# Two more weight slots, turned places in the expert tiles, and halved final products in a decoder block

### What does this kernel compute?

```python
def hier_moe(h, w_grp, b_grp, w_exp, b_exp, w_gate, w_up, w_down):
    ...
    p_e, e_idx = lax.top_k(jax.nn.softmax(logit_e, axis=-1), TOPK_EXP)
    gate = p_g * p_e / jnp.sum(p_e, axis=-1, keepdims=True)
    eid = (grp[:, None] * EXP_PER_GROUP + e_idx).reshape(-1)
    order = jnp.argsort(eid)
    tok = order // TOPK_EXP
    xs = t[tok]
    sizes = jnp.bincount(eid, length=N_EXPERTS).astype(jnp.int32)
    a = lax.ragged_dot(xs, w_gate, sizes)
    u = lax.ragged_dot(xs, w_up, sizes)
    y = lax.ragged_dot(jax.nn.silu(a) * u, w_down, sizes)
    y = y * gate.reshape(-1)[order][:, None].astype(y.dtype)
    return jax.ops.segment_sum(y, tok, num_segments=n).reshape(b, s, d)
...
    x = x + hier_moe(rmsnorm(x, g_norm2[l]), ...)
    return rmsnorm(x, g_final)
```

### Which lines change?

The ring has 23 slots: memory of the working area is laid out anew so that two more chunks fit. Chunk 20 is issued with those from 16 on, chunk 21 once the table's products are done (`table_ps`), and chunk 22 after `slots_ready`. The load of g_final, which ScalarE issued after `table_ps`, is issued by SyncE behind the last weights, into a slot that no chunk needs any more. A place in a tile is (place + 5 x tile) mod 64. The final products go in halves of 1024 columns, each stored by itself, with the next block's mean between the halves; ScalarE takes a square root ahead of the final squares, and the squares' scratch output lies elsewhere.

```diff
--- before.py
+++ after.py
@@ -58,6 +58,7 @@
 LEVELS = 7
 NO_ROW = 60000
 N_TABLE = TILES + 1
+TURN = 5
 
 
 RING = 0
@@ -204,11 +205,11 @@
         MOE = U + 12288
         xg, xgT = at(MOE, HALF), at(MOE + HALF, 8, 2, R)
         yb = at(MOE + 2 * HALF, HALF)
-        act_e, act_all = at(MOE + 3 * HALF, D_EXP), at(MOE + 3 * HALF + D_EXP, D_EXP)
-        act_h, actT = act_all[0:R], at(MOE + 4 * HALF, 4, R)
-        square = at(MOE + 2 * HALF, 4, T)
-        gfb = at(WORK, D)
+        act_e, act_all = at(TAB + 3 * P + T, D_EXP), at(TAB + 3 * P + T + D_EXP, D_EXP)
+        act_h, actT = act_all[0:R], at(TAB + P, 4, R)
+        square = at(MOE + 3 * HALF, 4, T)
         yfin = [at(U + t * D, D) for t in range(NT)]
+        fin_square = [x1[:, 1, :], x1[:, 2, :], x1[:, 3, :], at(RING, D)]
 
         def slot_in_mem(start):
             return mem[:, start:start + E_CHUNK]
@@ -223,8 +224,11 @@
         ring_slots = [slot_in_mem(RING + i * E_CHUNK) for i in range(2)]
         x1_slots = [slot_in_mem(YATT + i * E_CHUNK) for i in range(4)]
         e_ring = u_slots + [s for i in range(4) for s in (high_slots[i], low_slots[i])] + ring_slots + split_slots + \
-            x1_slots + [slot_in_mem(WORK + E_CHUNK)]
+            x1_slots + [slot_in_mem(MOE + 3 * HALF), slot_in_mem(WORK), slot_in_mem(WORK + E_CHUNK)]
         E_SLOTS = len(e_ring)
+        LAST_USES = N_EXP * E_CHUNKS - E_SLOTS
+        gfb = e_ring[LAST_USES % E_SLOTS]
+        assert E_CHUNKS <= LAST_USES % E_SLOTS and E_CHUNK == D
 
 
         w_loaded = [sem(f"w_loaded{s}") for s in range(SLOTS)]
@@ -299,17 +303,18 @@
         extra, upto, base, delta = route(N_EXP), route(N_EXP), route(N_EXP), route(N_EXP)
         pos = route(NT, N_EXP)
         slot = route(2, NT)
+        route_c = route(4 * 32 + R + N_TABLE + 8 + 2 * NT * 3 + 1 + 36)
         assert cur[0] <= WORK + 4096
         cur = [WORK]
         in_slot, in_tile = route(2 * NT, R), route(2 * NT, N_TABLE)
         worth = route(2 * NT, 3, N_TABLE)
         assert cur[0] <= WORK + 2048
-        cur = [TAB + 3 * P + T]
+        cur = [TAB + 3 * P]
         posp, over_k = route(2, NT, N_EXP), route(N_EXP, T // R - 1)
-        assert cur[0] <= TAB + 11 * P + T
-        cur = [MOE + 4 * HALF + 4 * R]
-        route_c = route(4 * 32 + R + N_TABLE + 8 + 2 * NT * 3 + 1 + 36)
+        assert cur[0] <= TAB + 3 * P + T
+        cur = [MOE + 3 * HALF + E_CHUNK]
         slot_u, n_u, s_u = route(2 * NT).bitcast(U32), route(2 * NT).bitcast(U32), route(2 * NT).bitcast(U32)
+        turned_u = route(2 * NT).bitcast(U32)
         n_f, s_f = route(2 * NT), route(2 * NT)
         table = route(N_TABLE, 3)
         gather_u, scatter_u = route(1).bitcast(U32), route(1).bitcast(U32)
@@ -429,15 +434,19 @@
             sp.wait_ge(x1_stored, 16 * NT)
             sp.wait_ge(sum_stored, 16 * (NT - 1))
             sp.wait_ge(yb_sent, 16)
-            for n in range(16, 20):
+            for n in range(16, 21):
                 load_ahead(n)
+            sp.wait_ge(table_ps, 1)
+            load_ahead(21)
             sp.wait_ge(slots_ready, 1)
-            load_ahead(20)
+            load_ahead(22)
 
             for n in range(E_SLOTS, N_EXP * E_CHUNKS):
                 tile, c = (n - E_SLOTS) // E_CHUNKS, (n - E_SLOTS) % E_CHUNKS
                 sp.wait_ge(e_done, tile * E_STEPS + (c // 2 if c < E_IN else c - E_IN // 2) + 1)
                 load_expert(n // E_CHUNKS, n % E_CHUNKS, n % E_SLOTS)
+            sp.wait_ge(e_done, LAST_USES // E_CHUNKS * E_STEPS + E_STEPS)
+            sp.dma_start(gfb, g_final.partition_broadcast(P)).then_inc(gf_loaded, 16)
             over = sp.value_load(ctrl_u[0:1, 0:1], min_val=0, max_val=TILES - OVER)
             with sp.If(over > 0):
                 with sp.Fori(0, TILES - OVER) as i:
@@ -454,9 +463,11 @@
                 sp.dma_start(yfin[t], sum_d[2 * P * t:2 * P * (t + 1), :].rearrange("(p c) d -> p (c d)", c=2)) \
                     .then_inc(yfin_loaded[t], 16)
             for t in range(NT):
-                sp.wait_ge(fin_dve, t + 1)
-                sp.dma_start(out[0, t * P:(t + 1) * P, :], yfin[t]).then_inc(out_stored, 16)
-            sp.wait_ge(out_stored, 16 * NT)
+                for half in range(2):
+                    cols = slice(half * HALF, (half + 1) * HALF)
+                    sp.wait_ge(fin_dve, 2 * t + half + 1)
+                    sp.dma_start(out[0, t * P:(t + 1) * P, cols], yfin[t][:, cols]).then_inc(out_stored, 16)
+            sp.wait_ge(out_stored, 16 * 2 * NT)
 
 
         @block.gpsimd
@@ -1174,8 +1185,6 @@
                                      accum_out=gsum[:, t:t + 1]).then_inc(route_exp, 1)
             act.wait_ge(route_arg, 2)
             nc.scalar.activation(diff, diff, ACT.Exp).then_inc(route_exp, 1)
-            act.wait_ge(table_ps, 1)
-            act.dma_start(gfb, g_final.partition_broadcast(P)).then_inc(gf_loaded, 16)
 
             def expert_tile(tile):
 
@@ -1196,9 +1205,10 @@
             with act.If(over > 0):
                 with act.Fori(0, TILES - OVER) as i:
                     expert_tile(i + OVER)
+            nc.scalar.activation(mean, mean, ACT.Sqrt)
             for t in range(NT):
                 act.wait_ge(yfin_loaded[t], 16)
-                nc.scalar.activation(x1[:, t, :], yfin[t], ACT.Square, accum_out=fsum[:, t:t + 1]) \
+                nc.scalar.activation(fin_square[t], yfin[t], ACT.Square, accum_out=fsum[:, t:t + 1]) \
                     .then_inc(squared, 1)
                 act.wait_ge(fin_mean, t + 1)
                 nc.scalar.activation(fmean[:, t:t + 1], fmean[:, t:t + 1], ACT.Sqrt).then_inc(fin_act, 1)
@@ -1595,9 +1605,11 @@
             then(V.tensor_tensor(posp, pick, pos.unsqueeze(1).to_broadcast([P, 2, NT, N_EXP]), ALU.mult))
             then(V.tensor_reduce(slot, posp, AX.X, ALU.add))
             then(V.tensor_copy(slot_u.rearrange("p (c t) -> p c t", c=2), slot))
-            V.tensor_scalar(n_u, slot_u, 6, None, ALU.logical_shift_right)
-            then(V.tensor_scalar(s_u, slot_u, R - 1, None, ALU.bitwise_and))
-            V.tensor_copy(n_f, n_u)
+            then(V.tensor_scalar(n_u, slot_u, 6, None, ALU.logical_shift_right))
+            then(V.tensor_copy(n_f, n_u))
+            then(V.scalar_tensor_tensor(out=turned_u, in0=n_f, scalar=float(TURN),
+                                        in1=slot.rearrange("p c t -> p (c t)"), op0=ALU.mult, op1=ALU.add))
+            then(V.tensor_scalar(s_u, turned_u, R - 1, None, ALU.bitwise_and))
             then(V.tensor_copy(s_f, s_u))
             V.tensor_tensor(in_slot, iota_slot.unsqueeze(1).to_broadcast([P, 2 * NT, R]),
                             s_f.unsqueeze(2).to_broadcast([P, 2 * NT, R]), ALU.is_equal)
@@ -1651,14 +1663,21 @@
 
 
             dve.wait_ge(gf_loaded, 16)
-            for t in range(NT):
+            def final_mean(t):
                 dve.wait_ge(squared, 4 + 4 * NT + t + 1)
                 V.tensor_scalar(fmean[:, t:t + 1], fsum[:, t:t + 1], 1.0 / D, EPS, ALU.mult, ALU.add) \
                     .then_inc(fin_mean, 1)
+
+            final_mean(0)
+            for t in range(NT):
                 dve.wait_ge(fin_act, t + 1)
                 then(V.reciprocal(fmean[:, t:t + 1], fmean[:, t:t + 1]))
-                V.scalar_tensor_tensor(out=yfin[t], in0=yfin[t], scalar=fmean[:, t:t + 1], in1=gfb,
-                                       op0=ALU.mult, op1=ALU.mult).then_inc(fin_dve, 1)
+                for half in range(2):
+                    cols = slice(half * HALF, (half + 1) * HALF)
+                    V.scalar_tensor_tensor(out=yfin[t][:, cols], in0=yfin[t][:, cols], scalar=fmean[:, t:t + 1],
+                                           in1=gfb[:, cols], op0=ALU.mult, op1=ALU.mult).then_inc(fin_dve, 1)
+                    if half == 0 and t + 1 < NT:
+                        final_mean(t + 1)
 
 
 INPUTS = ["x", "w_in", "w_uq", "w_qidx", "w_pa", "w_pb", "w_o", "w_grp", "b_grp",
```

### What does the profiler show before the change?

The page is one execution under the profiler, slowest core; times in us unless marked ns, Lnnn a source line. Parts: engine busy times, 40 slices in busy tenths (PEclk is TensorE's granted clock), DMA queues, the critical chain, the costliest instruction groups (busy, mean ns, idle before and its releaser), DMA issues.

```text
span 2626.5 us, 25087 instructions
## 1 busy us (share of the span) xinstructions
PE 2256.5 (86%) x9986; PEld 1446.2 (55%) x9986; DVE 846.0 (32%) x1448; ACT 572.1 (22%) x828; POOL 301.6 (11%) x519
## 2 busy tenths in 40 slices
PE   6999889999899998989999987987777777777774
PEld 5746667787777887777887763322232222222221
DVE  3356556323555235666343232100001000000002
ACT  4202443323233233233132220110000000000002
POOL 0031000000442004420000000111111111111110
PEclk9999999999999999999999997999999999999997
DMA  4222222233223332124544568999999999999996
GB/s 168 70 65 80 73 65 80 73 96 96 81 59 97 94 96 88 57 80 162 183 160 128 184 237 331 416 412 414 415 414 414 413 412 413 413 411 409 406 406 237
DMA packets 138861, 584.94 MB, mean 223 GB/s; under 512 B 20144, under 2 KB 22320, under 8 KB 84864
## 3 DMA queue, kind: packets, MB, share of 16 engines
q1 hardware_dynamic: 116288, 525.51, 52.4%
q10 hardware_dynamic: 12432, 38.22, 3.8%
q0 software_dynamic: 10032, 19.66, 2.8%
HBM read 560.78 MB, written 39.85 MB: 229 GB/s over the span
## 4 chain that ended last, share of the span: by engine, by line
PE 54%; DMA 31%; DVE 7%; ACT 3%; issue 2%; SPq 2%; POOL 1%; ACTq 0%; POOLq 0%; DVEq 0%
PE bank L594 30%; DMA mem<-w_up 18%; DMA streamed<-w_up 10%; PE bank L615 10%; PE bank L811 6%; PE bank L719 2%; DMA mem<-x_rows,mem 2%; SPq L404 2%; ACT parts L934 1%; DVE parts L1233 1%; PE bank L766 1%; PE bank L705 1%; DMA mem<-x 1%; PE bank L770 1%; DVE mem L1412 1%
## 5 line engine op out<-in xcount | busy, mean ns | idle before, releaser
L594 PE MATMUL bank<-parts 128*128 128x512 f32 x3648 | 869.1, 398 | 20.3 <-ACT mem L1065 6.3
L594 PEld LDWEIGHTS bank<-parts 128*128 128x128 f32 x3648 | 695.0, 192 | 174.5 <-issue 10.4
L811 PE MATMUL bank<-mem 128*64 128x512 f32 (+1 forms) x840 | 396.0, 621 | 111.9 <-DMA mem<-w_up 76.2
L1233 DVE TENSOR_TENSOR parts<-mem,parts 128x1024 fp32r<-128x1024 f32 (+1 forms) x208 | 260.5, 1254 | 686.6 <-ACT parts L934 684.9
L811 PE MATMUL bank<-streamed,mem 128*64 128x512 f32 x728 | 344.4, 621 | 83.9 <-DMA streamed<-w_up 63.7
L934 ACT ACTIVATE parts<-mem 128x1024 fp32r<-128x1024 f32 (+1 forms) x208 | 218.2, 1050 | 834.7 <-PE bank L594 518.9
L812 PE MATMUL bank<-mem 128*64 128x512 f32 (+1 forms) x840 | 392.4, 616 | 0.0
L812 PE MATMUL bank<-streamed,mem 128*64 128x512 f32 x728 | 350.6, 630 | 0.0
L811 PEld LDWEIGHTS bank<-mem 128*64 128x64 f32 x840 | 115.5, 145 | 361.2 <-issue 344.5
L615 PE MATMUL bank<-parts 128*128 128x512 f32 x1152 | 265.2, 391 | 3.3 <-DVE parts L1233 3.3
L811 PEld LDWEIGHTS bank<-streamed,mem 128*64 128x64 f32 x728 | 98.6, 143 | 300.9 <-issue 289.9
(11 more groups left out here) (237 smaller groups left out, 1780.2 us busy)
## 6 DMA issues: line engine op xcount, KB each, us to landing
mem<-w_gate SPq DMA_DIRECT2D x69, 1024.0 KB, 28.5
mem<-w_up SPq DMA_DIRECT2D x69, 1024.0 KB, 29.0
mem<-w_in SPq DMA_DIRECT2D x136, 512.0 KB, 3.6
streamed<-w_down SPq DMA_DIRECT2D x64, 1024.0 KB, 29.6
mem<-w_down SPq DMA_DIRECT2D x64, 1024.0 KB, 29.3
streamed<-w_gate SPq DMA_DIRECT2D x59, 1024.0 KB, 28.3
streamed<-w_up SPq DMA_DIRECT2D x59, 1024.0 KB, 29.1
mem<-w_o SPq DMA_DIRECT2D x32, 512.0 KB, 3.7
```

Source lines behind the costliest of these rows:

```text
L594: last = nc.tensor.matmul(banks[bank + f][:, :], lhsT=ww[:, kk, f * P:(f + 1) * P], rhs=xx[:, k, :], start=k == 0 and i == 0, stop=k == CK ...
L811: nc.tensor.matmul(bank[0:R, :], lhsT=weights[0], rhs=first, start=k == 0, stop=k == ks - 1)
L1233: V.tensor_tensor(low, at(RING + n % SLOTS * CHUNK, width), high.bitcast(F32), ALU.subtract) \
```

### What were the times without the change?

| | us |
|---|---|
| median of 3 runs (lowest, highest) | 2629.82 (2627.95, 2631.56) |
| the profiled execution: its own time | 2628.41 |
| its span | 2626.5 |
| TensorE busy | 2256.5 (86%) |
| VectorE busy | 846.0 (32%) |
| ScalarE busy | 572.1 (22%) |

### Faster or slower?

Faster: a run takes 0.75% less time than it did.

The changed kernel takes 2608.6 us (median of 6 runs, 2607.28 to 2610.3) against 2627.94 us of the kernel before in the same runs: a ratio of 0.9925, 95% interval 0.9915 to 0.9935, or 19.3 us less. The profiled span went from 2626.5 to 2607.1 us, 19.4 us less. TensorE's busy time stayed (2256.5 to 2254.0 us), and so did its granted clock over the span (0.957 to 0.959).

What follows compares the result with a forecast made beforehand. Weights were taken to bound the kernel, with 16 DMA engines full at about 413 GB/s from about 1610 us. 2629.8 less 3 (start), 10 (balance) and 2 (end) gave 2614.8, predicted as 2615 us, 8 in 10 between 2606 and 2626.

Steps and rivals of the forecast that it cites:

- the balance: DMA engines up to the weights' end: turning places by five spreads the surplus gather and scatter rows over all engines, 10 us.
- The start: 1600 to 1610 us, engines 0.09 busy: two chunks issued earlier and g_final's broadcast moved, up to 5.1 us, 3 after give-back.
- a later first gather: At the experts' start: first gather shares engines with one chunk more, vector chain has more steps; 2 us given back.
- The final stage: After the last product: Sqrt table load of 1.28 us leaves the chain, last product and store go in halves; 2 us.
- The prediction's rival: DMA engines: rows are not dealt by place, only 5 us remain, about 2625 us; no chance of its own given.
- the 29.88 us: Last w_up chunk's transfer near the weights' end, given as a sign that TensorE waits for the full DMA engines.

### Why was the prediction right, and where its terms were off?

The prediction was 2615 us, a gain of 15 us, and the measured gain is 19.3 us (2627.94 to 2608.6 us). Its main cause held; all three terms of its sum were mis-sized.

**The main cause: the turn evens out the DMA engines.** The stretch is bound by the weights' transfers, at about 413 GB/s over 16 engines, and a chunk counts as landed only when its slowest part is done. Each tile of 64 places was filled from place 0, so the gathers and scatters gave the same engines more rows, tile after tile, and these fell behind. From the first to the last of a weight chunk's sixteen landings (one per engine, as I read them) it was 2.6 us in the stretch from 1600 to 1700 us and 21.1 us from 2000 to 2100; with the turn it was 2.2 and 5.9 us. The last w_up chunk landed 19.05 us earlier (2563.35 against 2582.40 us), and the last expert, whose Silu needs it, was done 18.9 us earlier. In the kernel before, the mean share of the engines sank through 0.86, 0.39, 0.22, 0.16 and 0.06 per 5 us from 2570 us on; with the turn it is 0.80, 0.38, 0.02.

With the turn alone put into the kernel before, it took 2613.73 us against 2630.19; with the turn alone taken out of the changed kernel, it took 2622.44 us, and its span grew by 13.5 us (2607.1 to 2620.6). That the dealing of rows is the way it works, and not a change of places as such, is shown by two other turns: by 32 places per tile the kernel took 2621.95 us, as without any, and by 16 places 2616.61 us, between the two. That is the order of the busiest engine's surplus, counted from the routing with places dealt out in runs of four with a period of 32: 46 rows over the mean with no turn and with a turn by 32, 24 with 16, 5 with 5. The spans were 2620.6, 2621.1, 2614.7 and 2607.1 us.

By the Trainium skill's page DMA: Bandwidth & Descriptors, section on the descriptor swizzle, a transfer over 128 partitions goes to engine 8 x (partition / 64) + (partition / 4) mod 8; the four turns agree with it for these indirect transfers, and dealing modulo 16 (no gain from 16) or in blocks of eight (most of the gain from 32) do not. The period of 32 is what these runs show. The run of four they do not show by themselves: dealt in runs of two over all 16 engines, with the same period, the surplus would be 28, 4, 15 and 28 rows with no turn, 5, 16 and 32, which is the same order.

**The size of this term.** The prediction gave the balance 10 us, as an estimate by eye from the shape of the tail. It measured 13.5 us by the spans with the change's other parts in place. Alone on the kernel before it measured 15.3 us (2626.5 to 2611.2), of which 1.9 us were gained before the control words were ready, where the turn does nothing but lengthen the vector work; I take these for scatter between executions. A better estimate could be had from the routing: the surplus falls by 41 rows (46 to 5), a row is 4,096 bytes gathered and 4,096 bytes added, and one engine's sixteenth of 413 GB/s is 25.8 GB/s, so 0.32 us per row and 13 us.

The part that the prediction left out is not in the tail. Without the turn the sixteen landings moved apart until they were some 21 us apart, at about 2000 us, and no further: as I read it, the light engines had then finished all that the ring had given them and waited for the heavy ones. From 1650 to 2550 us the kernel before moved 370.51 MB and the changed one 372.34; without the turn the changed one moved 370.49. The 1.8 MB are an estimate of 4.4 us at 413 GB/s. The balance is not complete either: with the turn by five the landings were still 9.5 us apart from 2400 us on, which a surplus of 5 rows does not explain, and the cause of that stays open.

**The start: 5 us, not 3.** The prediction took two chunks of 2.54 us and gave back 2 us for a later first gather. That step failed. The gather was issued 1.0 us later (1591.26 against 1590.23 us), but its rows reached TensorE 0.5 us earlier (1599.37 against 1599.86). In the five kernels without the broadcast of g_final at the start, this took 8.1 to 8.3 us from the issue; in the three with it, 8.8 to 9.6 us. The broadcast moves as much as a chunk; whether its absence alone made the difference was not tried. The control words were ready 0.5 us earlier too (1608.76 against 1609.24 us), so nothing had to be given back: with the old ring and the old start alone put back, the span was 5.1 us longer, as much as two chunks, and the kernel took 2614.89 us.

**The final stage: half a microsecond at most, not 2 us.** The prediction took the Sqrt table load of 1.28 us off the chain and counted a half product and a half store less behind the last product. The load did leave the chain, as read. But the stage loads four blocks of 1,048,576 bytes and stores as many, 8.4 MB, which is 20 us at 420 GB/s, and from the first load's issue at 2583.64 us to the end were 23.5 us, where it had been 23.9. The squares came to wait for their loads: the fourth block's load landed at 2596.70 us, 3.3 us after the third where it had been 2.5, as the first stores, now earlier, share the engines with it. So the fourth square started only 0.95 us sooner after the first than before, and the two half products took 2.48 us where the whole one took 2.35. The last half store ended 4.4 us after its product (2602.7 to 2607.1), no sooner than the whole one before (4.3 us, 2622.2 to 2626.5). With the old final stage put back the kernel took 2608.97 us, with a span of 2607.1 us like the changed kernel's.

So by the spans the sum is 13.5 + 5.1 + 0 = 18.6 of 19.4 us; 0.8 us is unassigned, within the scatter of single profiled executions. The prediction's rival, that rows are not dealt by place and only 5 us remain, is refuted as a cause by the turns; its 5 us are somewhat low for what is left without the turn, which is 5.9 us by the spans and 7.8 by the medians (a ratio of 0.9970, 0.9959 to 0.9981).

One reading of the prediction needs care: the 29.88 us that it gave for TensorE's wait are the last w_up chunk's time from issue to landing. TensorE's own idle time ahead of that chunk was 1.24 us; from 1650 to 2600 us it waited 171.4 us for w_up chunks in the kernel before and 157.6 in the changed one.

### What carries over to other kernels?

Where many DMA engines share a stream and each transfer ends with the slowest, look at how their mean share falls when the stream ends: a slow fall was work dealt unevenly here, and its cost added up over the run although the share read full until then. The spread of one transfer's sixteen landings showed it from 1700 us on, long before the tail. Gathers and scatters of partly filled tiles are a source of it; rotating the filled places from tile to tile, by a step that visits every engine, cost one vector instruction here. And before a chain of computing is shortened beside transfers, divide the stage's bytes by the rate: a stage of 23.9 us with 20 us of bytes, and 4.3 us behind its last product, did not give the 2 us predicted.

### What did the runs show of the hardware that was not expected?

- A turn by 32 places of 64 is no turn for the DMA engines (2621.95 against 2622.44 us), and one by 16 gives about half (2616.61 us): these indirect transfers deal places out with a period of 32.
- One weight chunk's sixteen landings were up to 22 us apart while the mean share of the engines read 1.01 to 1.02 and the rate was 404 to 415 GB/s.
- The lower granted clock reached the last expert, and cost it next to nothing. TensorE had been busy 2.51 of the 5 us before 2560. The clock was 0.50 from 2560 to 2562 us, the lower of the two levels (1.2 GHz), and matmul pairs came every 0.85 us where they came every 0.43 later. The profile's chain shows no wait for weights after 2558.36 us, but the last w_up chunk landed only at 2563.35 us, and its first products started at 2563.65, at the higher clock. The last Silu came 3.9 us after that landing; in the kernel before, with the clock at 1.00, it was 3.8 us:

```profile
2555.00:2560.00 5.00, 2.51 (x13) 0.75 (x11) 0.00 (x0) 1.28 (x1) 0.31 (x2) 0.96 1.03 392
...
2560.00:2562.00 2.00, 2.00 (x8) 0.84 (x6) 0.00 (x0) 0.00 (x0) 0.00 (x0) 0.50 1.01 426
```
